# Norms folded into their neighbours, side loads moved to SyncE's queue: a two-block float32 kernel on one core

## The chip, the core and the metric

The kernel runs on one core of a Trainium2 chip. A core has a matmul engine (TensorE, PE in the rows; its weight loads are PEld), VectorE (DVE), ScalarE (ACT), GpSimd (POOL) and SyncE (SP), and 16 DMA engines that move data between main memory and the core's on-chip memory. The engines run their own instruction streams and meet at semaphores. The matmul engine adds up in eight banks. The metric is device time in microseconds of one execution, as the median of several runs.

## What is computed

A sequence of 256 tokens of width 1024 goes through two layers of a first block, a norm, an SSD/GLA layer, an attention layer and a last norm, all in float32. What matters here are the norms and what modulates them:

```
for l in range(2):
    mod = silu(c) @ ada_w[l] + ada_b[l]              # 6 x 1024 values per layer
    sh1, sc1, g1, sh2, sc2, g2 = split(mod, 6)
    h = rmsnorm(x, norm_mix[l]) * (1 + sc1) + sh1
    y = mixers(h @ w_in[l])                          # gating | stick-breaking attention
    x = x + g1 * concat(rmsnorm(ya), rmsnorm(yb)) @ w_out[l]
    h = rmsnorm(x, norm_ffn[l]) * (1 + sc2) + sh2
    x = x + g2 * experts(h, h @ peer_wq[l])
x = rmsnorm(x, final_norm)
x = x + ssd_gla(rms_norm(x, even_norm)); x = x + attention(rms_norm(x, odd_norm))
return rms_norm(x, final_norm_2)
```

## The kernel before

x stands in `x_fm` with features on partitions: 8 chunks of 128 features by 256 tokens; a norm's result goes to `h_fm` in the same layout. The program is a row of stages. Each is a `Block` with one instruction stream per engine and ends at a barrier of all engines (`stage_maker`); nothing of a stage starts before everything of the one before has ended. The stages of one layer of the first block are norm1, in1, mixing, norm_y, out1, norm2, prepare_router, query, experts. Behind layer 1 follow norm_final, norm3, in2, SSD and GLA stages, out2, norm4, in3, causal, moba, out3, norm5.

A norm stage (`norm`, L225) squares the chunks on ScalarE (L246), adds them over the partitions with a matmul by ones (L261), forms mean and reciprocal root (L270 VectorE, L249 ScalarE, L274 VectorE), scales chunk by chunk (L277) and, where there is a shift, adds it on ScalarE (L253). SyncE starts the first two weight groups of the next projection beside it (`start_loads`, L218).

A projection (`project`, L282) runs over units of two 128-feature groups (or one 128-token tile) by 8 input chunks; weight groups of 2 MB come through a ring of four slots in SyncE's queue (L322). The product of a unit is L350 or L340 on the matmul engine, its evacuation is on ScalarE (L395) or VectorE (L399; with the residual sum into x_fm L409 or L407). In in1 ScalarE first issues four loads for the gating (L425 to L428).

Layer 0 also computes the modulation of both layers: 96 side loads of 0.5 MB (`side_loads`, L176) go out in GpSimd's queue into five slots, and VectorE multiplies each by silu(c) and adds up along the row (`side_sums`, L187). 16 are in setup, 32 in in1, 12 in mixing, 14 in out1, 22 in query. In in1, out1 and query most of them stand behind the evacuations.

In mixing VectorE copies the last four chunks of y out of the banks (L558), behind values products (L508, L511) that wait for ScalarE's exponentials (L593). prepare_router transposes h_fm and the router's keys (L749, L753) and copies them. The experts stage ends with the sum into x_fm by chunks on VectorE (L1248). The causal stage builds a mask on GpSimd (L2041); L1649 is the attention's first product.

## Time and profile before

| | us |
|---|---|
| median of three runs | 2559.53 (2558.49 to 2559.82) |
| the profiled execution | 2562.83 |
| its span, first to last instruction | 2561.1 |
| matmul engine busy | 2194.0 (86%) |
| VectorE busy | 1223.0 (48%) |
| ScalarE busy | 492.7 (19%) |
| GpSimd busy | 522.1 (20%) |

A row of the profile names an engine, a line of the kernel and an operation. Times of rows are of the one profiled execution. In the order of time, "idle before" at a row's end is the time in which its engine did nothing ahead of it, and what ended that. A float32 product of 256 columns shows as two records of the matmul engine. The matmul engine's clock is granted at one of two levels, 1.2 or 2.4 GHz, shown as 0.50 and 1.00.

### The profile page before, as it was taken

The page shows a single profiled execution, that of the slowest core. Times are in us where ns is not written, and L with a number is a line of the kernel's source. Part 1 is how long each engine was busy: PE and PEld are TensorE (multiplying, and loading weights), DVE is VectorE, ACT ScalarE, POOL GpSimd, SP SyncE. Part 2 cuts the span into 40 slices and gives each one's busy share as a digit, 9 for nine tenths or more (in the row PEclk, how much of TensorE's full clock was granted, in tenths as well). Part 3 has the DMA queues.
Part 4 walks back from the last instruction along what each step waited for, and adds up shares of the span by engine and source line. Part 5 has one row for each costly group of instructions (what it writes and reads, how often), then busy time and mean ns, then how long its engine had stood idle before and what let it go on. Part 6 is the DMA issues. An engine that isn't in the chain of part 4 may idle for free. (4 is left out here: it accounts for less than half of the span.)

```text
span 2561.1 us, 28992 instructions
## 1 busy us (share of the span) xinstructions
PE 2194.0 (86%) x11288; PEld 1511.9 (59%) x11288; DVE 1223.0 (48%) x2510; ACT 492.7 (19%) x1132; POOL 522.1 (20%) x523
## 2 busy tenths in 40 slices
PE   1955989888899999978898999999997997468987
PEld 1734868677753334746776777633334865357765
DVE  4555477788654441131278788444422203541033
ACT  1030021266500000131111466200001002210022
POOL 3211102455343320000012555233300000000000
PEclk9978989999999999988999999999997998669989
DMA  7846568799899993313368999799973420033310
GB/s 280 326 151 226 208 234 321 281 391 389 310 405 424 423 407 144 132 66 134 121 229 308 364 391 401 294 423 424 423 306 115 148 84 1 1 132 128 135 66 17
DMA packets 165545, 625.14 MB, mean 244 GB/s; under 512 B 16816, under 2 KB 26704, under 8 KB 132512
## 3 DMA queue, kind: packets, MB, share of 16 engines
q1 hardware_dynamic: 94880, 369.17, 37.2%
q0 software_dynamic: 69120, 251.69, 25.3%
q10 hardware_dynamic: 1408, 2.43, 0.3%
q8 instruction: 90, 1.47, 0.2%
q14 instruction: 47, 0.39, 0.0%
HBM read 621.35 MB, written 1.05 MB: 243 GB/s over the span
## 5 line engine op out<-in xcount | busy, mean ns | idle before, releaser
L350 PE MATMUL bank<-h_fm,big 128*128 128x256 f32 x2208 | 500.2, 390 | 70.8 <-PEq L90 70.8
L350 PEld LDWEIGHTS bank<-h_fm,big 128*128 128x128 f32 x2208 | 432.5, 196 | 137.8 <-issue 76.0
L895 PE MATMUL bank<-big,h_fm 128*128 128x256 f32 x2048 | 467.2, 383 | 0.0
L956 PE MATMUL bank<-big 128*128 128x512 f32 x1024 | 456.3, 598 | 0.0
L895 PEld LDWEIGHTS bank<-big,h_fm 128*128 128x128 f32 x2048 | 385.7, 193 | 50.0 <-issue 0.8
L855 POOL DMA_INDIRECT big<-in_peer_u,fetch x192 | 231.4, 1205 | 653.6 <-DMA fetch<-fourth 398.0
L956 PEld LDWEIGHTS bank<-big 128*128 128x128 f32 x1024 | 189.4, 190 | 266.4 <-issue 266.3
L855 POOL DMA_INDIRECT big<-in_peer_v,fetch x192 | 209.1, 1089 | 356.5 <-DVE big L1128 112.7
L1116 DVE SCALAR_TENSOR_TENSOR big<-big,h_tok 128x1024 f32<-128x1024 f32 x128 | 152.9, 1224 | 39.0 <-DMA big<-in_peer_u,fetch 32.1
L399 DVE COPY big<-bank 128x512 f32<-128x512 f32 (+2 forms) x38 | 25.0, 657 | 288.6 <-PE bank L350 201.1
L261 PE MATMUL bank<-big,ones 128*128 128x256 f32 x192 | 62.7, 498 | 100.9 <-ACT big L246 100.9
L881 PE MATMUL bank<-big,h_fm 128*32 128x256 f32 x2048 | 130.1, 411 | 16.9 <-DMA big<-in_peer_ut 16.8
L187 DVE SCALAR_TENSOR_TENSOR big<-big 128x1024 f32<-128x1024 f32 x96 | 114.3, 1222 | 52.8 <-DMA big<-in_ada_t 41.5
L1058 ACT ACTIVATE big<-big,weight_t,neg_weight_t 128x128 f32<-128x128 f32 x320 | 132.0, 483 | 2.7
L946 PE MATMUL bank<-big,h_tok 128*128 128x128 f32 x640 | 92.4, 291 | 40.0 <-DVE h_tok L1167 23.9
L1128 DVE SCALAR_TENSOR_TENSOR big<-big,dots 128x1024 f32<-128x1024 f32 x62 | 79.7, 1285 | 98.1 <-DMA big<-in_peer_v,fetch 97.5
L1128 DVE SCALAR_TENSOR_TENSOR logit<-big,dots,logit 128x1024 f32<-128x1024 f32 x62 | 79.7, 1285 | 92.0 <-DMA big<-in_peer_v,fetch 91.2
L964 PE MATMUL bank<-big 128*32 128x512 f32 x1024 | 123.1, 598 | 0.0
L261 PEld LDWEIGHTS bank<-big,ones 128*128 128x128 f32 x192 | 48.3, 258 | 113.7 <-ACT big L246 104.0
L340 PE MATMUL bank<-big,h_fm 128*128 128x512 f32 (+1 forms) x288 | 114.5, 555 | 0.0
L1102 ACT ACTIVATE big<-bank 128x512 f32<-128x512 f32 x4 | 2.2, 594 | 570.1 <-PE bank L964 570.1
L946 PEld LDWEIGHTS bank<-big,h_tok 128*128 128x128 f32 x640 | 84.5, 203 | 45.8 <-DVE h_tok L1167 27.7
(284 smaller groups left out, 2061.0 us busy)
## 6 DMA issues: line engine op xcount, KB each, us to landing
big<-in_peer_ut SPq DMA_DIRECT2D x128, 1024.0 KB, 7.0
big<-in_peer_v SPq DMA_DIRECT2D x128, 1024.0 KB, 7.8
big<-in_ada_t POOLq DMA_DIRECT2D x96, 512.0 KB, 5.7
big<-in_w_in SPq DMA_DIRECT2D x10, 2048.0 KB, 10.7
big<-in_even_w_in SPq DMA_DIRECT2D x10, 2048.0 KB, 7.8
big<-in_peer_wq SPq DMA_DIRECT2D x8, 2048.0 KB, 10.1
big<-in_odd_w_in SPq DMA_DIRECT2D x8, 2048.0 KB, 8.2
big<-in_w_out SPq DMA_DIRECT2D x4, 2048.0 KB, 10.1
```

The lines of the kernel that those rows point to most:

```text
L187: nc.vector.scalar_tensor_tensor(out=slot, in0=slot, scalar=1.0, in1=m.c_wide, op0=ALU.mult, op1=ALU.mult, accum_out=m.mod_raw[:, n:n + 1] ...
L340: last = nc.tensor.matmul(m.ps[i % 8][:, 0:cols], act_in[:, k, u * P:(u + 1) * P], w[:, k, 0:cols], start=(k == 0), stop=(k == kchunks - 1))
L350: last = nc.tensor.matmul(m.ps[i % 8][:, h * T:(h + 1) * T], w[:, k, f:f + P], act_in[:, k, :], start=(k == 0), stop=(k == kchunks - 1))
L855: nc.gpsimd.indirect_dma_start(out=row(n), out_offset=None, in_=u_rows if n < FETCHES else v_rows, in_offset=bass.IndirectOffsetOnAxis(ap= ...
L881: end = nc.tensor.matmul(m.ps[2][FEW * g:FEW * (g + 1), 0:T], m.h_fm[:, c, FETCHED:P], u_slots[(GROUPS * r + g) % SLOTS][:, c, :], start=( ...
L895: end = nc.tensor.matmul(out, m.h_fm[:, c, P:T], u_slots[(GROUPS * r + g) % SLOTS][:, c, :], start=(c == 0), stop=(c == C - 1), skip_group ...
L946: end = nc.tensor.matmul(m.ps[6 + n % 2][:, k * KEYS:(k + 1) * KEYS], m.hot1[:, n % 2, k, :], m.hot2[:, n % 2, k, :], start=True, stop=True)
L956: end = nc.tensor.matmul(m.ps[6 + x][:], w[:, key, 0:P], v_slots[(U_LOADS + n) % SLOTS][:, j, x * BANK:(x + 1) * BANK], start=(key == 0), ...
L964: end = nc.tensor.matmul(m.ps[3 * x][FEW * q:FEW * (q + 1), :], w[:, key, P:DENSE], v_slots[(U_LOADS + k + q // 2) % SLOTS][:, q % 2, x * ...
L1058: end = nc.scalar.activation(m.hot2[:, n % 2, k, :], m.hot2[:, n % 2, k, :], ACT.Relu, bias=m.weight_t[:, t:t + 1], scale=m.neg_weight_t[: ...
L1116: nc.vector.scalar_tensor_tensor(out=row(n), in0=row(n), scalar=1.0, in1=m.own_rows[n // TURN], op0=ALU.mult, op1=ALU.mult, accum_out=dots ...
L1128: end = nc.vector.scalar_tensor_tensor(out=total, in0=row(n), scalar=weight, in1=total, op0=ALU.mult, op1=ALU.add)
```

## The change

The norms norm1, norm_y, norm2, norm_final, norm3, norm4 and norm5 are taken apart (norm_ssd and norm_gla stay stages). Squares and sums stand at the end of the stage that makes the input: setup, experts, mixing, out1, out2, out3. Mean, root and scaling stand at the start of the projection that reads the result, whose first unit waits chunk by chunk. norm_final and norm3 become one (`TwoNorms`): sums of squares of x and of x times the first gain give both roots. norm5 keeps a stage for scaling and storing. A dummy root (`table_of_roots`) puts ScalarE's table in place at the end of a stage. prepare_router goes into query, behind its second unit; causal goes into in3. The side loads move from GpSimd to SyncE, between the weight groups; there are none in mixing, 20 in out1 and 28 in query, and in projections they stand ahead of each evacuation. The first one or two weight groups of a projection are loaded from the stage before.

```diff
@@ setup @@
             nc.sync.dma_start(m.c_wide, c.to_broadcast([P, D])).then_inc(s.first_side, 16)
+            side_loads(nc, m, sp, SIDE_SLOTS)
             nc.sync.dma_start(m.vecs[:], vectors).then_inc(s.loaded, 16)
             nc.sync.dma_start(m.x_fm[:], x).then_inc(s.loaded, 16)
+            side_loads(nc, m, sp, SIDE_FIRST - SIDE_SLOTS)
+            start_loads(nc, m, m.weight_ring, ahead[0:1])
+            side_loads(nc, m, sp, SIDE_FIRST + SIDE_SLOTS)
+            start_loads(nc, m, m.weight_ring, ahead[1:2], 1)
             sp.wait_ge(s.loaded, 32)
...
+class Norm:
...
+    def sum(self, pe, c, squared):
+        nc, m, k = self.nc, self.m, c % self.width
+        pe.wait_ge(m.sem.squared, squared)
+        nc.tensor.matmul(m.ps[self.bank + c // self.width][:, 0:T], m.ones[:], self.squares[:, c, :],
+                         start=(k == 0), stop=(k == self.width - 1))
...
+    def scale(self, dve):
+        nc, m, s = self.nc, self.m, self.m.sem
+        self.means(dve)
+        for g in range(self.sets):
+            dve.wait_ge(s.norm_root, g + 1)
+            nc.vector.reciprocal(m.norm_rstd[:, g, :], m.norm_root[:, g, :]).then_inc(s.norm_rstd, 1)
+            dve.wait_ge(s.norm_rstd, g + 1)
+            for c in range(g * self.width, (g + 1) * self.width):
+                nc.vector.scalar_tensor_tensor(out=self.dst[:, c, :], in0=self.src[:, c, :], scalar=self.gain[:, c:c + 1],
+                                               in1=m.norm_rstd[:, g, :], op0=ALU.mult, op1=ALU.mult).then_inc(s.norm_scaled, 1)
+
+    def finish(self, act):
+        nc, m, s = self.nc, self.m, self.m.sem
+        for g in range(self.sets):
+            act.wait_ge(s.norm_mean, g + 1)
+            nc.scalar.activation(m.norm_root[:, g, :], m.norm_mean[:, g, :], ACT.Sqrt).then_inc(s.norm_root, 1)
...
@@ project, SyncE @@
+            if late is not None:
+                start_loads(nc, m, ring, [late], 1)
+            if router is not None:
+                router.load()
...
+                    if side is not None:
+                        side_loads(nc, m, sp, side_from + side[0] // 2)
...
+            if following is not None:
+                for n, w in enumerate(following[1]):
+                    if side is not None:
+                        side_loads(nc, m, sp, side_from + side[0] + (2, len(by_engine["dve"]))[n] * side[1])
+                    sp.wait_ge(s.pe_done, sum(len(x[2]) for x in loads[:n + 1]))
+                    start_loads(nc, m, following[0], [w], n)
@@ project, the matmul engine @@
+                if router is not None and i == 2:
+                    router.turn(pe)
...
+                            if head is not None and i == 0 and h == 0:
+                                head.ready(pe, k)
...
+                if tail is not None and i >= 2:
+                    for c in (2 * i - 4, 2 * i - 3):
+                        tail.sum(pe, c, i - 1)
+            if tail is not None:
+                for c in range(C - 4, C):
+                    tail.sum(pe, c, c // 2 + 1)
@@ project, ScalarE @@
             if gating is not None:
                 gating.load(act)
+            if head is not None:
+                head.finish(act)
...
+            if tail is not None:
+                for c in range(0, C, 2):
+                    act.wait_ge(s.dve_done, c // 2 + 1)
+                    tail.square(c, 2)
+                table_of_roots(nc, m)
@@ project, VectorE @@
+            if head is not None:
+                head.scale(dve)
...
             for i in by_engine["dve"]:
+                if side is not None:
+                    side_sums(nc, m, dve, side[1])
                 dve.wait_ge(s.pe_done, i + 1)
                 units[i][5](view(i)).then_inc(s.dve_done, 1)
-                if side is not None:
-                    side_sums(nc, m, dve, side[1])
@@ mixing, the matmul engine @@
             values(2)
+            pe.wait_ge(s.capped, 4)
+            for c in range(4):
+                following.sum(pe, c, 1)
             values(3)
+            for c in range(4, C):
+                following.sum(pe, c, c - 2)
@@ experts @@
+            sp.wait_ge(s.rows_free, 2 * FETCHES)
+            start_loads(nc, m, m.weight_ring, weights)
...
+            for c in range(C):
+                following.sum(pe, c, c + 1)
...
+            for c in range(C):
+                act.wait_ge(s.dve_done, c + 1)
+                following.square(c)
+            table_of_roots(nc, m)
```

The order of instructions shows it at three places. On ScalarE, from the boundary into in1 of layer 0: before (norm1, then in1)

```order
L246 ACTIVATE big<-x_fm 128x512 x4
L249 ACT_TABLE_LOAD
L249 ACTIVATE big<-big 128x256
L253 ACTIVATE h_fm<-h_fm,mod 128x256 x8
L88 UNCONDITIONAL_BRANCH
L354 UNCONDITIONAL_BRANCH
L425 DMA big<-in_ws_t 128x1024
L426 DMA big<-in_gm_vnorm 128x512
L427 DMA big<-in_gm_bs 1x8x128
L428 DMA big<-in_gm_bs 1x8x128
```

and now (setup, then in1; L272 is the root, L276 the shift)

```order
L243 ACTIVATE big<-x_fm 128x512 x4
L88 UNCONDITIONAL_BRANCH
L505 UNCONDITIONAL_BRANCH
L591 DMA big<-in_ws_t 128x1024
L592 DMA big<-in_gm_vnorm 128x512
L593 DMA big<-in_gm_bs 1x8x128
L594 DMA big<-in_gm_bs 1x8x128
L272 ACT_TABLE_LOAD
L272 ACTIVATE big<-big 128x256
L276 ACTIVATE h_fm<-h_fm,mod 128x256 x8
```

The root and the shifts moved behind the four gating loads. On the matmul engine, the end of mixing and out1 of layer 0: before (L261 are the sums of norm_y and norm2)

```order
L508 MATMUL bank<-big 64x256 x2
L511 MATMUL bank<-big 64x128 x2
L508 MATMUL bank<-big 64x256 x2
L511 MATMUL bank<-big 64x128 x2
L88 UNCONDITIONAL_BRANCH
L255 UNCONDITIONAL_BRANCH
L261 MATMUL bank<-big,ones 128x256 x8
L88 UNCONDITIONAL_BRANCH
L325 UNCONDITIONAL_BRANCH
L350 MATMUL bank<-h_fm,big 128x256 x64
```

and now (L673 and L676 are the values products, L248 the sums, L495 the projection)

```order
L673 MATMUL bank<-big 64x256 x2
L676 MATMUL bank<-big 64x128 x2
L248 MATMUL bank<-big,ones 128x256 x4
L673 MATMUL bank<-big 64x256 x2
L676 MATMUL bank<-big 64x128 x2
L248 MATMUL bank<-big,ones 128x256 x4
L88 UNCONDITIONAL_BRANCH
L462 UNCONDITIONAL_BRANCH
L495 MATMUL bank<-h_fm,big 128x256 x48
L248 MATMUL bank<-big,ones 128x256 x2
L495 MATMUL bank<-h_fm,big 128x256 x16
L248 MATMUL bank<-big,ones 128x256 x6
```

The sums moved between products, and one stage went. On SyncE, setup and in1 of layer 0: before

```order
L146 DMA big<-in_c 128x1024
L147 DMA vecs<-in_vectors 128x246
L148 DMA x_fm<-in_x_fm 128x2048
L88 UNCONDITIONAL_BRANCH
L231 UNCONDITIONAL_BRANCH
L218 DMA big<-in_w_in 128x8x512 x2
L88 UNCONDITIONAL_BRANCH
L313 UNCONDITIONAL_BRANCH
L322 DMA big<-in_w_in 128x8x512 x3
```

and now (L188 are the side loads, L229 and L451 weight groups; from SyncE's third instruction on)

```order
L188 DMA big<-in_ada_t 128x1024 x5
L146 DMA vecs<-in_vectors 128x246
L147 DMA x_fm<-in_x_fm 128x2048
L188 DMA big<-in_ada_t 128x1024 x6
L229 DMA big<-in_w_in 128x8x512
L188 DMA big<-in_ada_t 128x1024 x10
L229 DMA big<-in_w_in 128x8x512
L88 UNCONDITIONAL_BRANCH
L434 UNCONDITIONAL_BRANCH
L451 DMA big<-in_w_in 128x8x512 x2
L188 DMA big<-in_ada_t 128x1024 x12
L451 DMA big<-in_w_in 128x8x512
```

The weight groups stand between side loads, in one queue with them.

## Rows read from the trace of the kernel before

**Rows 1.** Order of time, layer 1, experts' end to in1: start, duration in us, engine, line.
```profile
1011.37 3.23 DVE L1248 SCALAR_TENSOR_TENSOR x_fm<-bank,mod,x_fm 128x256 f32<-128x256 f32 x8 [4.75 <-PE bank L1015]
...
1015.59 2.19 ACT L246 ACTIVATE big<-x_fm 128x512 f32<-128x512 f32 x4 [9.18 <-PEq L90]
...
1021.72 0.42 DVE L270 TENSOR_SCALAR big<-bank 128x256 f32<-128x256 f32 x1 [7.13 <-PE bank L261]
...
1022.63 1.75 DVE L274 RECIPROCAL big<-big 128x256 f32<-128x256 f32 x1 [0.48 <-ACT big L249]
1024.41 3.26 DVE L277 SCALAR_TENSOR_TENSOR h_fm<-x_fm,gain,big 128x256 f32<-128x256 f32 x8
...
1029.24 16.55 PE L350 MATMUL bank<-h_fm,big 128*128 128x256 f32 x64 [7.56 <-PEq L90]
...
1031.00 0.66 ACTq L428 DMA_DIRECT2D big<-in_gm_bs  x1
```
**Rows 2.** Order of time, layer 1, mixing to out1: a table load, the end of mixing.
```profile
1104.46 1.28 ACT L585 ACT_TABLE_LOAD   x1
...
1105.75 0.84 ACT L585 ACTIVATE big<-big 128x768 f32<-128x768 f32 x1
...
1129.30 0.65 PE L508 MATMUL bank<-big 128*64 128x256 f32 x4 [0.72 <-ACT big L593]
...
1130.24 0.42 DVE L558 COPY big<-bank 128x256 f32<-128x256 f32 x1 [1.17 <-PE bank L511]
...
1145.98 30.02 PE L350 MATMUL bank<-h_fm,big 128*128 128x256 f32 x128 [8.23 <-PEq L90]
```
**Rows 3.** Order of time, layer 1, out1's last residual sum to query.
```profile
1176.04 0.88 DVE L409 SCALAR_TENSOR_TENSOR x_fm<-bank,mod,x_fm 128x256 f32<-128x256 f32 x2 [6.03 <-PE bank L350]
...
1178.62 3.72 PE L261 MATMUL bank<-big,ones 128*128 128x256 f32 x16 [2.61 <-ACT big L246]
...
1185.59 3.30 ACT L253 ACTIVATE h_fm<-h_fm,mod 128x256 f32<-128x256 f32 x8 [2.34 <-DVE h_fm L277]
...
1189.90 1.94 PE L749 MATMUL bank<-ident,h_fm 128*128 128x128 f32 x8 [7.57 <-PEq L90]
...
1194.77 45.49 PE L350 MATMUL bank<-h_fm,big 128*128 128x256 f32 x202 [1.43 <-PEq L90]
```
**Rows 4.** Order of time, end of layer 1's experts and first product of in2.
```profile
1941.68 3.23 DVE L1248 SCALAR_TENSOR_TENSOR x_fm<-bank,mod,x_fm 128x256 f32<-128x256 f32 x8 [4.75 <-PE bank L1015]
...
1974.21 65.15 PE L350 MATMUL bank<-h_fm,big 128*128 128x256 f32 x288 [7.02 <-PEq L90]
```
**Rows 5.** Order of time, around norm4, the attention's first product, norm5's mean.
```profile
2344.67 0.41 DVE L407 TENSOR_TENSOR x_fm<-bank,x_fm 128x256 f32<-128x256 f32 x1
...
2357.52 57.74 PE L350 MATMUL bank<-h_fm,big 128*128 128x256 f32 x256 [7.02 <-PEq L90]
...
2473.65 0.93 PE L1649 MATMUL bank<-big 64*128 64x128 f32 x8 [3.30 <-PEq L90]
...
2551.96 0.42 DVE L270 TENSOR_SCALAR big<-bank 128x256 f32<-128x256 f32 x1 [5.78 <-PE bank L261]
```
**Rows 6.** Order of time, layer 0: setup, in1, the end of in1, query.
```profile
20.62 1.23 DVE L187 SCALAR_TENSOR_TENSOR big<-big 128x1024 f32<-128x1024 f32 x1 [4.80 <-DMA big<-in_ada_t]
...
59.69 16.63 PE L350 MATMUL bank<-h_fm,big 128*128 128x256 f32 x64 [7.56 <-PEq L90]
...
134.72 0.53 POOL L176 DMA_DIRECT2D big<-in_ada_t  x1 [0.62 <-DVE big L187]
...
141.49 1.23 PE L480 MATMUL bank<-big 64*128 64x256 f32 x4 [10.08 <-PEq L90]
...
261.75 57.74 PE L350 MATMUL bank<-h_fm,big 128*128 128x256 f32 x256 [1.43 <-PEq L90]
```
**Rows 7.** Side loads' landing; a stretch (window, length, engines' busy, clock, DMA share, GB/s).
```profile
DMA to landing us min/median/max: 3.4/5.7/12.9
...
1182.40:1190.00 7.60, 0.10 (x1) 0.13 (x2) 5.41 (x10) 3.72 (x9) 0.00 (x0) 0.64 1.05 407
```

More of the change, by code:

```diff
@@ L91, in stage_maker, with setup @@
     return stage
-def setup(nc, m, stage, x, vectors, c):
+def setup(nc, m, stage, x, vectors, c, first, ahead):
     s = m.sem
@@ L209, with start_loads @@
 AHEAD = 2
[L212 to L215 removed]
+def start_loads(nc, m, ring, weights, at=0):
+    for n, w in enumerate(weights, at):
         kchunks = w.shape[0] // P
[L217 removed]
+        slot = ring[n].rearrange("p (k n) -> p k n", k=kchunks)
         nc.sync.dma_start(slot[:, :, 0:w.shape[1]], w.rearrange("(k p) n -> p k n", p=P)).then_inc(m.sem.started[n], 16)
[L221 removed]
+        m.starts[n] += 1
@@ new lines, in last_norm, with _ @@
+def last_norm(nc, m, stage, norm, store):
+    s = m.sem
+    with stage("norm5") as block:
+        @block.sync
+        def _(sp):
+            for c in range(0, C, 2):
+                sp.wait_ge(s.norm_scaled, c + 2)
+                nc.sync.dma_start(store[:, c:c + 2, :], norm.dst[:, c:c + 2, :]).then_inc(s.stored, 16)
+            sp.wait_ge(s.stored, 16 * C // 2)
+        @block.scalar
+        def _(act):
+            norm.finish(act)
+        @block.vector
+        def _(dve):
+            norm.scale(dve)
@@ L226, in norm @@
+def norm(nc, m, stage, name, src, dst, chunks, gain, width=None, ahead=None):
     s = m.sem
@@ L278, in _, with project @@
                                                    in1=m.rstd[:, g, :], op0=ALU.mult, op1=ALU.mult).then_inc(s.scaled, 1)
-def project(nc, m, stage, name, act_in, kchunks, loads, ring, beside=None, side=None, gating=None):
+def project(nc, m, stage, name, act_in, kchunks, loads, ring, beside=None, side=None, gating=None,
+            head=None, tail=None, late=None, following=None, router=None, pool_work=None):
     s = m.sem
@@ L1886, in first_block @@
     groups = lambda w, order: [columns(w, n * GROUP, GROUP) for n in order]
-    norm(nc, m, stage, "norm1", m.x_fm, m.h_fm, C, gain(0), chunk(0), ahead=groups(w_in, (0, 1)))
     a = m.a = carve(m, {
@@ L1909, in first_block @@
         (columns(w, n * G, G), "feature", [residual(nc, m, 4 * n + 2 * u, chunk(2)) for u in range(2)]) for n in range(2)], m.weight_ring,
-            side=(2, 3, None) if side else None)
-    norm(nc, m, stage, "norm2", m.x_fm, m.h_fm, C, gain(1), chunk(3), ahead=groups(w_q, (0, 1)))
+            side=(4, 4, None) if side else None, head=norm_y, tail=norms[1],
+            following=(m.query_ring, groups(w_q, (0, 1))))
     m.a = a = routing_memory(m)
-    prepare_router(nc, m, stage, one("peer_k1", "l k n -> (l k) n"), one("peer_k2", "l k n -> (l k) n"))
     w = w_q
```

280 lines of the change are left out of this document (180 added, 100 removed).

## The prediction

> **What bounds the kernel now.** I read the engine shares first: the matmul engine is busy 86% of the span, so a saving must come from its idle stretches. I then followed the order of time around every place where it idles. They are nearly all stage ends around a norm. In layer 1 the last residual sum ends at 1014.60 (1011.37 + 3.23), and the first product of the next projection starts at 1029.24 [rows 1]: 14.6 us in which the matmul engine only adds squares. Between the two lie a stage boundary of 1.0 us (1014.60 to 1015.59), squares, sums, mean, root, reciprocal, scaling, shifting and another boundary. The same gap is 15.3 us for the norm of y [rows 2], 17.9 us for norm2 with the router's stage [rows 3], 29.3 us for the two norms before the second block [rows 4], 12.4 us for norm4 [rows 5]. The second view is the same order of time in layer 0: from the first product of in1 to that of query it takes 202.1 us (59.69 to 261.75), in layer 1 165.5 us (1029.24 to 1194.77) [rows 1, 3, 6]. The 36.5 us of difference are the side sums of the modulation on VectorE, and stage ends of 6.8 us (GpSimd's last issue at 134.72, the next stage at 141.49) where others take 1.0 [rows 6]: the software queue's loads land in 5.7 us at the median [rows 7], and 5.7 + 1.0 is that end. So GpSimd's stage end waits for its transfers to land.
>
> Does SyncE's? That decides the second half of the change. In the norm2 stage of layer 1 the transfers run at 407 GB/s and full share over all of 1182.40 to 1190.00, and the next stage starts at 1189.90 [rows 3, 7]. Its last shift ends at 1188.9. The boundary passed in 1.0 us with 2 MB in flight, so SyncE doesn't wait.
>
> **One norm with a shift, before layer 1's in1.** x is ready at X. ScalarE squares the last chunk (+0.46), the table load follows (+1.28) and the dummy root (+0.2): X + 1.95. The sums on the matmul engine follow by chunks and end at X + 1.0, hidden. Boundary: X + 2.95. In the new in1, ScalarE issues the four gating loads ahead of the root: 2.45 us (the stage starts at 1029.2, the last issue ends at 1031.66) [rows 1]. Those were hidden under products and are now on the path. Then root 0.45, reciprocal 1.79 until the first scaling starts (1022.63 to 1024.41), first chunk 0.45, its shift 0.45: X + 8.6. Later chunks come each 0.41 us, and a product of one chunk takes 0.43 at full clock, so scaling is ahead of products. Saved: 14.6 - 8.6 = **6.0**.
>
> **The norm of y (layer 1).** Four sums of squares, 0.46 us each (3.72 for 16 passes, two a chunk [rows 3]), now stand in front of the last values product; 0.7 us of idle ahead of it takes some (1129.30 [rows 2]), and I charge 1.45. ScalarE's squares stand ahead of its Exp table load, which moves behind them; that delay, 0.6 us, is parallel to the 1.45. Tail 1.95, boundary 1.0, then mean 0.42, root 0.47, reciprocal 1.8, first chunk 0.45: 3.2. Y + 6.1 + 1.45 against 15.3 (1130.66 to 1145.98): **7.8**. The second set's reciprocal comes 3.4 us after the first; four products at half clock take 3.4 too, so it costs nothing.
>
> **Norm2 and the router (layer 1).** The sums of chunks 0 and 1 stand between units 2 and 3: +0.9. The root table is already in place, so no load: X + 0.6 (square) + 1.0 (sums) + 1.0 + 3.7 = X + 6.2. The ten transposes and the stage around them leave the gap, but the transposes, 2.2 us at full clock, go into query's unit stream. 17.9 - 6.2 - 0.9 - 2.2 = **8.6**.
>
> **The two norms before the second block.** ScalarE makes 16 squares of 0.41 us behind the residual, ending at X + 3.8; table and root make it X + 5.3, boundary 6.3. VectorE then does two means, the combined one, root, one reciprocal, one chunk: 4.2. X + 10.5 against 29.3: 18.8. Had the sums run at half clock (0.85 a sum, 16 of them) they would end at X + 11 and the saving would be 13. The engine is busy to X - 1.5, so I take **18**. The second set, scaling x in place, ends 12 us into in2; the first evacuation is due at 13.6, which covers it, as the squares cover the rest.
>
> **Norm4, the mask and norm5.** 12.4 - 5.7 - 0.9 = **5.9** [rows 5]. The mask's stage goes: the matmul engine idled 3.30 us before the attention where it idles 1.43 between ordinary stages [rows 3, 5], about **1.7**. Norm5's mean starts 5.8 us after x is ready [rows 5] and will at 3.1, less 0.9 for the two sums: **1.8**.
>
> **Layer 0.** Without side sums in mixing and without GpSimd's ends it should take what layer 1 takes: 36.5, and the two norm savings of 7.8 and 8.6: **52.9**. The side sums go into in1 (32), out1 (20) and query (28). In out1 VectorE has 7.9 of scaling, 5 loaded slots at 1.15 and 15 at 1.25, the pace at which 0.5 MB arrive at 407 GB/s: 32.4, beside 33.2 for the products. That is a tie, and its cover is gone if loads are slower (below).
>
> **Setup.** GpSimd issued its second five loads only behind its memsets and masks, so VectorE sat 4.8 us [rows 6]; the stage waited again at its end. Now 11.6 MB (a broadcast row, 16 side loads, x, one weight group) must land before the last sum: 28.5 us at 407 GB/s after a start of 4 to 5, last sum at 33. Gain 0.4, two SyncE issues 0.9, boundary: in1 at 35.1. There the root waits for the four gating loads (2.45) and, this once, its table load (1.28): first product at 35.1 + 6.9 = 42.0 against 59.69: **17.7**. Bounds: 12 if VectorE keeps its 4.8 us of waiting, 20 if the loads overlap more.
>
> **Sum.** 6.0 + 7.8 + 8.6 + 18 + 5.9 + 1.7 + 1.8 + 52.9 + 17.7 = 120.4. The profiled execution took 2562.8 (span 2561.1, 1.7 around it), 3.3 above the median of 2559.5. 2562.8 - 120.4 = 2442.4, and at the median **2439**. I keep the start of a projection at half clock as it is: the clock fell soon after the sums (mean 0.64 over 1182.40 to 1190.00 [rows 7]), and the new gaps of 4.7 us and more still contain such a fall.
>
> A table load lasts 1.28 us here, and the next activation starts 1.29 after it began (1104.46, 1105.75) [rows 2]. The Trainium skill (ScalarE: Activation LUTs, What ACT_TABLE_LOAD costs) adds a drain of 1.38 us and counts 2.66 for each switch, which would speak against this change: six loads that ran beside sums before now stand on the path (both mixing tails, both experts tails, out3's tail, in1 of layer 0). By that page the saving would be 8 us smaller, 2447; by the row it is as summed, and the row decides.
>
> **Rivals.**
> *Side loads starve behind weights.* They share one queue with 2 MB groups, and a group ahead adds 5 us to a landing: 5.7 + 5 = 10.7. Five slots then feed a sum each (10.7 + 1.8) / 5 = 2.5 us. In out1 of layer 0 that is up to 10 us more (only the loads behind the first query group suffer), in query 28 sums end at 69 instead of 61: +18, 2457. For it: SyncE stops at waits for products with side loads behind them. Against: out1 has 17 sums' data ahead of that wait. Chance 0.18. The Trainium skill (DMA: Bandwidth & Descriptors, Queues, rings and completion order) says that an engine alternates between queues packet by packet but takes one queue's descriptors in order; by that rule the two queues of before shared, and now a side load gets nothing until the group ahead is through, which is this rival.
> *The clock stays up.* With sums in the tail and shorter gaps, projections could start at full clock. 64 passes took 16.55 and 128 took 30.02 [rows 1, 2], which fits 0.21 a pass and 3.1 for the start; eight starts: up to -25, 2414. Chance 0.10, since all new gaps are over 4 us.
> *SyncE waits for transfers at stage ends after all.* Setup +9, out1 of both layers +4 and +6: 2458. [rows 7] speaks against it; 0.04.
> *Slower than before.* If the side chain's pace became the bound of all of layer 0, 96 sums would have to reach the experts 50 us beyond the present 321 before the other savings are eaten. With 70 us where VectorE does other work, that is (371 - 70) / 96 = 3.1 us a sum, a landing of 14 us; the longest of 96 was 12.9 [rows 7]. From there on it is 2565 and more. Chance 0.02.
> *The tails don't hide.* If squares and sums queue up behind evacuations, the stage ends grow, and each of nine norms gives back its 2.5 us: 2461. The residual engine and the squaring engine are different and both idle there; 0.03.
>
> **How the numbers follow.** Forecast 2439, chance 0.63, its own spread 2430 to 2451 (setup 12 to 20, the double norm 13 to 19). Range 2422 to 2464: it takes in starvation and SyncE's wait, and leaves out the full clock gain and the slower case. A change within 0.2% (5 us, about what a measurement of this kernel can tell from none) would need 115 of the 120 us to vanish: 0.01. Faster 0.97, slower 0.02.
>
> **What would show it.** In the new profile: side loads on SyncE, and stage boundaries of 1.0 us in layer 0. First product of in1 near 42, of query near 191, the experts' first product near 251 instead of 321. The gaps named above: 8.6, 6.1, 6.2, 10.5, 5.7. On VectorE, waits for in_ada_t in out1 of layer 0 would show starvation; a granted clock of 1.00 at the first products would show the second rival. I am wrong if the gaps stay above 10 us, or if layer 0 from first to first product takes more than 160 us.

## The result, and the profile after

| | us |
|---|---|
| before, on the same chip | 2559.0 (2557.5 to 2559.8, four runs) |
| after | 2467.7 (2464.3 to 2472.3, four runs) |
| ratio | 0.9645, 95% interval 0.9625 to 0.9665 |
| profiled execution of after, its span | 2472.3, 2470.5 |

The change saves 91.3 us. 120.4 were forecast, to 2439 with a range that ended at 2464: right direction, three quarters of the size, outside the range. To see where the rest stayed I cut both spans at the same four points, the first scores product of each experts stage and its last fold product (L868 and L1015 before, L1047 and L1194 after).

| stretch, us | before | forecast | after | missed |
|---|---|---|---|---|
| up to the first experts stage | 321.1 | 250.5 | 260.4 | 9.9 |
| experts, layer 0 | 691.9 | 691.9 | 698.3 | 6.4 |
| between the experts stages | 240.5 | 218.1 | 218.0 | -0.1 |
| experts, layer 1 | 689.8 | 689.8 | 699.9 | 10.1 |
| behind them | 617.7 | 590.3 | 593.9 | 3.6 |

**The gaps at norms closed as worked out.** Order of time in after, around layer 1's in1 and out1, layer 1's query, in2 and in3: start, duration, engine, line, and the idle time before. They answer to [rows 1 to 5].

```profile
957.02 3.23 DVE L1433 SCALAR_TENSOR_TENSOR x_fm<-bank,mod,x_fm 128x256 f32<-128x256 f32 x8 [4.75 <-PE bank L1194]
...
965.08 0.66 ACTq L594 DMA_DIRECT2D big<-in_gm_bs  x1
965.78 0.42 ACT L272 ACTIVATE big<-big 128x256 f32<-128x256 f32 x1 [3.58 <-issue]
...
969.19 16.02 PE L495 MATMUL bank<-h_fm,big 128*128 128x256 f32 x64 [6.96 <-ACT h_fm L276]
...
1070.85 0.42 DVE L728 COPY big<-bank 128x256 f32<-128x256 f32 x1 [2.30 <-PE bank L676]
...
1077.64 23.32 PE L495 MATMUL bank<-h_fm,big 128*128 128x256 f32 x96 [4.93 <-DVE h_fm L265]
...
1108.76 0.88 DVE L575 SCALAR_TENSOR_TENSOR x_fm<-bank,mod,x_fm 128x256 f32<-128x256 f32 x2 [6.89 <-PE bank L495]
...
1116.87 15.58 PE L495 MATMUL bank<-h_fm,big 128*128 128x256 f32 x64 [5.38 <-ACT h_fm L276]
...
1874.97 3.23 DVE L1433 SCALAR_TENSOR_TENSOR x_fm<-bank,mod,x_fm 128x256 f32<-128x256 f32 x8 [4.75 <-PE bank L1194]
...
1888.90 65.31 PE L495 MATMUL bank<-h_fm,big 128*128 128x256 f32 x288 [5.26 <-DVE h_fm L316]
...
2260.27 0.76 DVE L573 TENSOR_TENSOR x_fm<-bank,x_fm 128x256 f32<-128x256 f32 x2 [13.92 <-PE bank L495]
...
2267.28 33.01 PE L495 MATMUL bank<-h_fm,big 128*128 128x256 f32 x145 [4.40 <-DVE h_fm L265]
```

From the end of the row that completes the input to the next first product: 8.9, 6.4, 7.2, 10.7 and 6.3 us, where 8.6, 6.1, 6.2, 10.5 and 5.7 were forecast and 14.6, 15.3, 17.9, 29.3 and 12.4 stood before. The one that is off by more than 0.6 is query's, 7.2 for 6.2. In the first, the root (965.78) starts at once behind the gating loads' issues (965.08 + 0.66): ScalarE's queue is the path, as foreseen.

**In layer 0 the side sums wait behind weight groups.** The same view, setup to query: SyncE's issues, and who waits.

```profile
17.49 0.43 SPq L229 DMA_DIRECT2D big<-in_w_in  x1
18.39 17.28 SPq L188 DMA_DIRECT2D big<-in_ada_t  x10
35.71 0.44 SPq L229 DMA_DIRECT2D big<-in_w_in  x1
37.37 0.38 SPq L451 DMA_DIRECT2D big<-in_w_in  x1
...
174.95 0.43 SPq L229 DMA_DIRECT2D big<-in_peer_wq  x1
176.50 14.38 SPq L188 DMA_DIRECT2D big<-in_ada_t  x8
```
```profile
28.96 1.22 DVE L199 SCALAR_TENSOR_TENSOR big<-big 128x1024 f32<-128x1024 f32 x1 [5.46 <-DMA big<-in_ada_t]
...
34.08 1.23 DVE L199 SCALAR_TENSOR_TENSOR big<-big 128x1024 f32<-128x1024 f32 x1
...
186.74 1.23 DVE L199 SCALAR_TENSOR_TENSOR big<-big 128x1024 f32<-128x1024 f32 x1 [4.80 <-DMA big<-in_ada_t]
...
214.94 1.23 DVE L199 SCALAR_TENSOR_TENSOR big<-big 128x1024 f32<-128x1024 f32 x1 [8.07 <-DMA big<-in_ada_t]
```
```profile
45.07 15.59 PE L495 MATMUL bank<-h_fm,big 128*128 128x256 f32 x64 [23.30 <-ACT h_fm L276]
...
154.93 23.87 PE L495 MATMUL bank<-h_fm,big 128*128 128x256 f32 x96 [4.97 <-DVE h_fm L265]
...
192.03 2.08 PE L248 MATMUL bank<-big,ones 128*128 128x256 f32 x4 [3.74 <-ACT big L243]
199.05 17.09 PE L495 MATMUL bank<-h_fm,big 128*128 128x256 f32 x64 [4.94 <-ACT h_fm L276]
...
260.39 4.82 PE L1047 MATMUL bank<-big 128*128 128x128 f32 x41 [1.72 <-PEq L90]
```

SyncE's stage end doesn't wait: it issues 2 MB at 35.71 and stands in the next stage at 37.37. But in setup and again in out1 a 2 MB group is issued in front of side loads, and the sum that needs the next one waits 5.5 and 4.8 us. Setup's last sum ends at 35.3, where 33 was forecast. In out1 VectorE's last residual sum, its square and the last sums of squares (192.03) come that much later. In1's first product is at 45.1 (forecast 42), query's at 199.1 (191), the experts' at 260.4 (251). The sums wait in in1 (7.4 and 5.5 us) and in query (8.1, at 214.94) too, and there it costs next to nothing: from in1's first product to mixing's it takes 73.1 us in layer 0 and 72.9 in layer 1, and query's products run on without a gap. A wait of a side sum matters in setup and out1 alone, where the stage's last work stands behind it.

**The experts stages are longer, though rounds 8 to 13 hold no changed instruction.** A round is counted from one start of the 64 small products (L1060 in after, L881 before) to the next. These six rounds in layer 0 and in layer 1, after, then before: window, length, busy time of PE, PEld, DVE, ACT and POOL with counts, granted clock, DMA share, GB/s.

```profile
443.25:623.71 180.46, 157.66 (x1118) 129.56 (x1117) 139.27 (x239) 110.63 (x306) 91.01 (x80) 0.93 0.97 375
1360.24:1541.43 181.19, 157.86 (x1117) 129.14 (x1116) 140.04 (x239) 110.45 (x305) 91.75 (x80) 0.93 0.97 374
```
```profile
504.36:678.13 173.77, 152.37 (x1117) 126.76 (x1117) 139.08 (x237) 110.47 (x306) 92.74 (x80) 0.96 0.99 391
1435.01:1606.97 171.96, 153.33 (x1118) 127.34 (x1117) 139.64 (x239) 110.65 (x306) 93.68 (x80) 0.95 0.99 398
```

The same work takes 15.9 us more in the two layers together. TensorE is busy 9.8 us longer for it, at a lower clock, and idle 6.1 us longer. The DMA engines are nearly as occupied as before and move 4 to 6% less per us. Two things that the prediction did not weigh for these stages could do that: where the loads land, and the clock.

### The profile page after: what moved, and what is told of

It is laid out like the page before. It is cut to its first block and busy times, and to the rows that moved or that the text cites. A ratio compares the mean times of both kernels' runs of the same rounds, so it can differ in the third digit from the quotient of the medians.

```text
span 2470.5 us, 28751 instructions
## 1 busy us (share of the span) xinstructions
PE 2180.6 (88%) x11288; PEld 1502.4 (61%) x11288; DVE 1221.6 (49%) x2508; ACT 499.2 (20%) x1158; POOL 463.0 (19%) x427
## 3 DMA queue, kind: packets, MB, share of 16 engines
HBM read 621.35 MB, written 1.05 MB: 252 GB/s over the span
## 5 line engine op out<-in xcount | busy, mean ns | idle before, releaser
L495 PE MATMUL bank<-h_fm,big 128*128 128x256 f32 x2208 | 500.7, 390 | 82.5 <-ACT h_fm L276 40.6
L495 PEld LDWEIGHTS bank<-h_fm,big 128*128 128x128 f32 x2208 | 432.6, 197 | 149.3 <-issue 88.1
L1034 POOL DMA_INDIRECT big<-in_peer_v,fetch x192 | 201.5, 1049 | 377.9 <-DVE big L1313 115.6
L1301 DVE SCALAR_TENSOR_TENSOR big<-big,h_tok 128x1024 f32<-128x1024 f32 x128 | 153.1, 1223 | 53.9 <-DMA big<-in_peer_u,fetch 45.1
L1060 PE MATMUL bank<-big,h_fm 128*32 128x256 f32 x2048 | 135.8, 424 | 20.1 <-DMA big<-in_peer_ut 20.0
L199 DVE SCALAR_TENSOR_TENSOR big<-big 128x1024 f32<-128x1024 f32 x96 | 115.5, 1224 | 45.1 <-DMA big<-in_ada_t 43.0
L1125 PE MATMUL bank<-big,h_tok 128*128 128x128 f32 x640 | 95.9, 298 | 46.1 <-DVE h_tok L1352 40.7
L1060 PEld LDWEIGHTS bank<-big,h_fm 128*32 128x32 f32 x2048 | 71.0, 122 | 78.6 <-issue 48.3
L1283 ACT ACTIVATE big<-bank 128x512 f32<-128x512 f32 x4 | 2.2, 594 | 570.1 <-PE bank L1143 570.1
L561 ACT ACTIVATE big<-bank 128x512 f32<-128x512 f32 x38 | 22.7, 598 | 439.3 <-PE bank L495 414.2
```

Source lines behind the costliest of these rows:

```text
L199: nc.vector.scalar_tensor_tensor(out=slot, in0=slot, scalar=1.0, in1=m.c_wide, op0=ALU.mult, op1=ALU.mult, accum_out=m.mod_raw[:, n:n + 1] ...
L495: last = nc.tensor.matmul(m.ps[i % 8][:, h * T:(h + 1) * T], w[:, k, f:f + P], act_in[:, k, :], start=(k == 0), stop=(k == kchunks - 1))
L1034: nc.gpsimd.indirect_dma_start(out=row(n), out_offset=None, in_=u_rows if n < FETCHES else v_rows, in_offset=bass.IndirectOffsetOnAxis(ap= ...
L1060: end = nc.tensor.matmul(m.ps[2][FEW * g:FEW * (g + 1), 0:T], m.h_fm[:, c, FETCHED:P], u_slots[(GROUPS * r + g) % SLOTS][:, c, :], start=( ...
L1125: end = nc.tensor.matmul(m.ps[6 + n % 2][:, k * KEYS:(k + 1) * KEYS], m.hot1[:, n % 2, k, :], m.hot2[:, n % 2, k, :], start=True, stop=True)
L1301: nc.vector.scalar_tensor_tensor(out=row(n), in0=row(n), scalar=1.0, in1=m.own_rows[n // TURN], op0=ALU.mult, op1=ALU.mult, accum_out=dots ...
```

## The experiments

All were timed beside the kernel before, on four chips; every ratio is to the runs of before on the same chip (medians 2559.0, 2556.5, 2558.3 and 2561.9).

### Where the loads land

The diff adds `m.scrap`, 4 bytes per partition, in front of most other buffers. It takes 32, and `m.big`, where nearly every load goes, begins at byte 64288 instead of 64256, a multiple of 256.

```diff
-    m.scrap = sb("scrap", [P, 1])
     m.ones = sb("ones", [P, P])
...
     m.big = sb("big", [P, 8 * D + KEYS * T])
+    m.scrap = sb("scrap", [P, 1])
```

> The changed kernel with its one new buffer, m.scrap, set up after m.big instead of ahead of m.ones; no instruction is added, taken away or moved. In the changed kernel m.big begins at byte 64288 of the partitions, 32 bytes past a multiple of 256; here at 64256, a multiple of 256, as in the kernel before. Theory 1 (address): the two experts stages of the changed kernel, of which no instruction changed in rounds 8 to 13, took 6.3 and some 11 us longer than before because every load into m.big lands off a multiple of 256 bytes and moves 362 to 399 GB/s where the kernel before had 384 to 409; with the address back they are as before, side and weight loads of layer 0 land sooner as well: 2444 to 2452 us. Theory 2 (order): the experts lost it to the change of order (a wait of TensorE that lets the granted clock fall to 0.90 in a round), whatever the address: 2464 to 2472 us, as the changed kernel.

The next two add such a buffer to the kernel before, of 4 and of 128 bytes; between them the changed kernel once more.

> The kernel before with m.scrap, an unused buffer of 4 bytes per partition, set up behind m.ident: m.big begins 32 bytes later, at 64288, and nothing else differs. Theory 1 (address): rounds 8 to 13 of both experts stages lengthen, 6.3 and 8.7 us or more, and so do waits for loads elsewhere: 2573 to 2582 us. Theory 2 (order): 2559 us, within 0.1%.

> The changed kernel as it is, on the same chip as the others, to be the base of their comparisons. Both theories: 2464 to 2472 us, with experts rounds 8 to 13 at 180 us again in both layers.

> The kernel before with an unused buffer of 128 bytes per partition behind m.ident: m.big begins at 64384, 128 bytes past a multiple of 256. Theory 1 by multiples of 256 (the Trainium skill, DMA: Bandwidth & Descriptors, How a descriptor splits into AXI transactions: a transfer that does not start on a multiple of 256 bytes begins with a transaction from the boundary below): as slow as the shift by 32, 2573 to 2582 us. Theory 1 with a finer grain (64 or 128 bytes suffice): 2559 us. Theory 2 (order): 2559 us as well, so this run tells only together with the shift by 32.

| | median (lowest to highest), us | ratio to before |
|---|---|---|
| changed, as it is | 2465.1 (2459.0 to 2468.5) | 0.9638 (0.9620 to 0.9656) |
| changed, scrap last | 2460.8 (2449.2 to 2467.0) | 0.9617 (0.9591 to 0.9642) |
| before + 32 bytes | 2563.8 (2557.4 to 2570.2) | 1.0019 (1.0002 to 1.0036) |
| before + 128 bytes | 2561.1 (2551.0 to 2572.2) | 1.0018 (1.0000 to 1.0037) |
| before | 2559.0 (2549.0 to 2567.4) | |

Time to landing says it more plainly, where the loads follow each other closely: the gathered rows of the second half of the experts stages, before, changed with scrap last, and before with 32 and with 128 bytes (count and median us).

```profile
big<-in_peer_v,fetch POOLq DMA_INDIRECT x192, 14.8
```
```profile
big<-in_peer_v,fetch POOLq DMA_INDIRECT x192, 14.8
```
```profile
big<-in_peer_v,fetch POOLq DMA_INDIRECT x192, 15.7
```
```profile
big<-in_peer_v,fetch POOLq DMA_INDIRECT x192, 15.7
```

They land after 14.7 or 14.8 us in all ten profiles with whole rows and `m.big` on a multiple of 256, and after 15.7 or 15.8 in all four with it 32 or 128 bytes further. A 2 MB load of out2's weights that goes out first shows less: 7.5 to 8.0 us in the ten, 8.0 to 8.6 in the four. Most other medians overlap. So the shift delays such loads by some 6%, by 32 or by 128 alike. The Trainium skill (DMA: Bandwidth & Descriptors, How a descriptor splits into AXI transactions) says that a descriptor not starting on 256 bytes begins with a transaction from the boundary below; the rows of the shift by 128 agree (15.7, as with 32). But it is worth 2 to 5 us of this kernel, not the 15 to 20 that theory 1 wanted, and at the edge of what these runs can tell from nothing (1.0002 to 1.0036, 1.0000 to 1.0037). Rounds 8 to 13 took 173.8 and 173.7 in the changed kernel this time, 170.2 and 173.4 with scrap last. So their 180 us was in part one execution's own.

### The queue and ScalarE's order

All four on the version with scrap last ("the base"); its first products of in1, out1, query and experts are at 44.3, 153.9, 197.4 and 258.5.

Side loads back on GpSimd, in setup and in the projections of layer 0:

```diff
-            if side is not None:
-                side_loads(nc, m, sp, side_from + side[0] + side[1] * len(by_engine["dve"]))
...
+                if side is not None:
+                    side_loads(nc, m, pool, side_from + side[0] + side[1] * len(by_engine["dve"]))
...
-        nc.sync.dma_start(m.side[n % SIDE_SLOTS], m.ada_t[n]).then_inc(s.side_loaded[n % SIDE_SLOTS], 16)
+        nc.gpsimd.dma_start(m.side[n % SIDE_SLOTS], m.ada_t[n]).then_inc(s.side_loaded[n % SIDE_SLOTS], 16)
```

> The version with m.scrap behind m.big (2460.8 us; first products of layer 0 at 44.3 in in1, 153.9 in out1, 197.4 in query, 258.5 in experts), with one part undone: the side loads are issued by GpSimd again, in setup, in1, out1 and query, and by SyncE no more. Theory 1 (the move of the queue gains what the prediction says: GpSimd's end of a stage waits for the landing of its last side load, SyncE's does not): every stage end behind side loads waits again, some 5 to 8 us at the ends of setup, in1, out1 and query; the sums' waits behind weight groups (5.5 us in setup, 4.8 us in out1) go at the same time; net experts' first product at 268 to 276, time 2470 to 2478 us. Theory 2 (the move loses as much as it gains, since weight groups stand ahead of side loads): experts' first product at 256 to 262, time 2456 to 2464 us.

Weight groups behind the side loads:

```diff
-            side_loads(nc, m, sp, SIDE_FIRST - SIDE_SLOTS)
+            side_loads(nc, m, sp, SIDE_FIRST)
             start_loads(nc, m, m.weight_ring, ahead[0:1])
...
-                        side_loads(nc, m, sp, side_from + side[0] + (2, len(by_engine["dve"]))[n] * side[1])
+                        side_loads(nc, m, sp, side_from + side[0] + len(by_engine["dve"]) * side[1])
```

> The version with m.scrap behind m.big, with SyncE's order changed in two places: in setup the first weight group of in1 is issued behind the sixteenth side load instead of the eleventh, and in out1 both weight groups of query behind all side loads instead of between them. Theory 1 (of the 9.8 us that layer 0 falls short, the waits of VectorE's side sums behind a 2 MB weight group are the largest part): the 5.5 us wait in setup and the 4.8 us wait in out1 go, in1's first product at 39.5 to 41.5, query's 8 to 9 us earlier than 197.4, time 2451 to 2454 us. Theory 2 (the weights come too late instead): the first products wait for their weights as long as the sums did, experts' first product at 256 to 260, time 2458 to 2463 us.

Root ahead of the gating loads, its table loaded in setup:

```diff
+            act.wait_ge(s.squared, C // 2)
+            nc.scalar.activation(m.scrap[:], m.squares[:, 0, 0:1], ACT.Sqrt)
...
-            if gating is not None:
-                gating.load(act)
             if head is not None:
                 head.finish(act)
+            if gating is not None:
+                gating.load(act)
```

> The version with m.scrap behind m.big, with ScalarE's order changed: in1 computes the norm's root ahead of issuing the four gating loads, and setup ends with a square root of one column, so that its table is loaded there. Theory 1 (ScalarE's queue is the path from the mean to the root): the four issues of 2.45 us leave the path in both layers and the table load of 1.28 in layer 0: in1's first product at 40.6 instead of 44.3, the gap at the second in1 6.2 instead of 8.6 us, time 2453 to 2456 us. Theory 2 (something else is late as well, the mean or the weights): under 2 us of gain in all, 2459 to 2462 us.

Both orders:

> The version with m.scrap behind m.big with both orders at once: in setup and out1 SyncE issues the weight groups behind the side loads, in in1 the root stands ahead of the gating loads, and setup loads the root's table. Theory (the two gains lie on different stretches and add): 2460.8 less 12.1 less 7.5, 2441 us, range 2436 to 2447, with in1's first product at 36 to 38. Rival (both work on the same stretch ahead of the first product of layer 0, so that up to 3.7 us are counted twice): 2444 to 2448 us.

| | median, us | ratio | first products: in1, query, experts |
|---|---|---|---|
| base | 2460.8 | 0.9617 (0.9591 to 0.9642) | 44.3, 197.4, 258.5 |
| side loads on GpSimd | 2484.1 | 0.9696 (0.9665 to 0.9727) | 54.7, 222.6, 283.5 |
| weights behind side loads | 2448.7 | 0.9562 (0.9530 to 0.9595) | 39.2, 190.3, 251.2 |
| root first | 2453.3 | 0.9580 (0.9550 to 0.9609) | 40.4, 194.5, 255.2 |
| both orders | 2443.7 | 0.9550 (0.9523 to 0.9578) | 35.4, 185.8, 246.4 |

With side loads on GpSimd, its last issue in layer 0's in1 and the next stage:

```profile
123.21 0.53 POOL L188 DMA_DIRECT2D big<-in_ada_t  x1 [0.62 <-DVE big L199]
```
```profile
129.94 1.23 PE L641 MATMUL bank<-big 64*128 64x256 f32 x4 [3.17 <-PEq L90]
```

Again 6.7 us from the last issue to the next stage, as [rows 6] had it. The move of the queue is worth 23 us by the medians and 20 by the ratios, net of the two waits that it brought (25.0 to the experts' first product). GpSimd's wait is shown. It is not all of the 25.0, and the experts' first product at 283.5 lies beyond the 268 to 276 that I expected: in setup the sums came slower too, most of them after 0.6 to 0.8 us of idle time for their load, so that of 10.4 us at in1's first product some 5 are the stage's end and 5 the slower feed. With the weights behind, the two waits in setup and out1 are gone. The experts' first product is at 251.2, the forecast's 251; that the numbers meet is in part luck, since in1's is at 39.2 where 42 was forecast, and the order is not the one that was forecast. The price: query's first product now waits for its weights.

```profile
180.28 2.92 PE L248 MATMUL bank<-big,ones 128*128 128x256 f32 x12
190.26 10.03 PE L495 MATMUL bank<-h_fm,big 128*128 128x256 f32 x33 [7.06 <-DMA big<-in_peer_wq]
```

With root first, the gap at layer 1's in1 is 6.9 us instead of 8.9, where 6.2 was expected. In layer 0 mean and root stand behind each other, 3.9 us earlier for the first product:

```profile
36.52 0.42 DVE L256 TENSOR_SCALAR big<-bank 128x256 f32<-128x256 f32 x1 [1.62 <-PEq L90]
36.98 0.42 ACT L274 ACTIVATE big<-big 128x256 f32<-128x256 f32 x1 [18.96 <-DVE big L256]
```

Both together are at 2443.7, 17.1 below the base: within the range for adding, and 0.3 from the rival's, so the time doesn't tell the two apart. In1's first product does. At 35.4 it is 8.9 earlier, and 5.1 and 3.9 are 9.0: the gains add. This version beats both kernels.

### What paces the experts stages

> The kernel before as it is, for a second profile on the chip of these runs. If the experts stages of the kernel before are steady, rounds 8 to 13 take 172 to 174 us in both layers as in its first profile; if their length varies from execution to execution whatever the kernel (theory: TensorE waits for rows there, and each wait decides the granted clock of its round), they lie between 170 and 181 us like those of the changed kernel. Time 2559 us.

It took 2557.4 us (2550.6 to 2570.1), ratio 1.0008 (0.9984 to 1.0031); its rounds 8 to 13 lasted 174.0 and 170.7. The "before family" is the kernel before with or without a shifted buffer, the "changed family" every version of the changed kernel. Over all profiles with whole rows and unfilled waits rounds 8 to 13 last 170.7 to 177.0 in the first and 170.2 to 181.7 in the second. Then half of each gathered row, in three kernels (what it leaves out stands in the text of the first):

```diff
-                    out=row(n), out_offset=None, in_=u_rows if n < FETCHES else v_rows,
+                    out=row(n)[:, 0:D // 2], out_offset=None,
+                    in_=(u_rows if n < FETCHES else v_rows).rearrange("e (h n) -> (e h) n", h=2),
```

> The kernel before with the indirect loads of both experts stages fetching 512 numbers of a row instead of 1024 (and not of the right rows; the other half of each buffer is set to zero once per stage): it leaves out half of the rows' traffic and nothing of any engine's work, so what it computes is not the reference. Theory 1 (the experts stages vary from execution to execution because TensorE waits there for VectorE, which waits for rows): rounds 8 to 13 last 160 to 170 us instead of 170 to 182, all executions lie within 5 us of each other instead of 20, and the stage is equally long in all three kernels with half rows. Theory 2 (the variation comes from the granted clock alone, whatever the rows): same lengths and the same spread as with whole rows.

> The changed kernel with m.scrap behind m.big and the same half rows (same parts left out as in the kernel before with half rows). Theory 1: its experts stages are as long as those of the kernel before with half rows within 2 us in each layer, and its saving against that kernel is the sum of what is seen outside the experts stages: 59.7 to 62.6 before the first experts stage, 22.4 between the two, 20 to 23 behind, 103 to 107 us. Theory 2: the saving stays 98 us and the experts stages differ by up to 10 us still.

> The changed kernel itself, with m.big 32 bytes past a multiple of 256, and the same half rows. Theory 1 with the address as a cause that acts through the loads' rate: with half of the rows' traffic the experts stages do not feel it, and the difference to the version with m.scrap behind m.big shrinks from 4.3 us to the 2 or 3 us of the front. If the address costs something else than transfer rate, the difference stays 4 us or more.

2544.8 us (2541.7 to 2552.8), 2447.2 (2439.2 to 2452.4) and 2450.1 (2442.9 to 2455.5), with 2558.3 for whole rows. Rounds 8 to 13 last 170.4 and 167.4, 173.3 and 171.2, 170.2 and 168.4. Half of the rows' traffic is worth 13 us and half of the spread (11 us instead of 23). Theory 1 has the direction right and the sizes not: 160 to 170 us, 5 us of spread, and stages equal within 2 us were expected. The saving between the first two is 97.6, as it was with whole rows (98.2), and 103 to 107 was wanted, which speaks against the rows as the reason why the changed family is longer. It doesn't settle it: in these two profiles 98.5 us are saved outside the experts stages, and the stages' 8.5 us of difference stand against profiled executions 5.2 above and 2.4 below their medians. The third kernel, with the shifted buffers, is 2.9 us behind the second where 2 to 3 was expected, within the intervals.

Last, the clock. A round ends with a wait for its last quad, a group of four small products (eight records). In after:

```profile
503.07 2.07 PE L1125 MATMUL bank<-big,h_tok 128*128 128x128 f32 x8 [3.42 <-DVE h_tok L1352]
505.07 5.57 PE L1060 MATMUL bank<-big,h_fm 128*32 128x256 f32 x64
...
529.11 1.05 PE L1125 MATMUL bank<-big,h_tok 128*128 128x128 f32 x8
...
561.90 1.16 PE L1125 MATMUL bank<-big,h_tok 128*128 128x128 f32 x8 [3.08 <-DVE h_tok L1352]
562.98 3.66 PE L1060 MATMUL bank<-big,h_fm 128*32 128x256 f32 x64
```

Behind the first wait the quad takes 2.07 instead of 1.05 us and the small products 5.57 instead of 3.66, so the clock was 1.2 GHz for a while; behind the last it wasn't. Of the twelve such waits of both stages 10 are followed by a slow quad (1.8 us or more) in after, 7 and 5 in the two profiles of before; the texts below have 9, 6 and 5. What a lower clock costs a round, two rounds of the kernel before with half rows show, columns as above:

```profile
582.87:609.80 26.93, 24.25 (x187) 20.60 (x186) 24.06 (x41) 18.46 (x52) 16.72 (x14) 1.00 0.82 285
637.65:667.39 29.74, 27.05 (x187) 21.85 (x186) 19.47 (x33) 18.30 (x52) 11.89 (x10) 0.90 0.69 244
```

TensorE is idle 2.7 us in both, so the 2.8 us that TensorE is busy longer are the 2.8 by which the round is longer. With whole rows further waits for VectorE come on top. I filled the round's last wait with products, on the version with both orders and on before:

```diff
+                if keep:
+                    pe.wait_ge(s.woven, made["quad", n - 2])
+                    for k in range(keep):
+                        nc.tensor.matmul(m.ps[6 + n % 2][:, 0:T], m.ones[:], m.h_fm[:, k % C, :], start=True, stop=True)
                 pe.wait_ge(s.hot1_ready, n + 1)
```

> The version with both orders (2443.7 us), and in each of rounds 8 to 13 of both experts stages TensorE does ten products of 128x256 with a result that is overwritten, ahead of the wait for the round's last quad (waits of 2.9 to 3.4 us in the traces; ten products are 2.3 us at the full clock). Nothing that is needed changes. Theory 1 (the experts stages are longer in the changed kernel because more of these twelve waits are followed by the lower clock: 9 of 12 in its trace, 5 and 6 in the two of the kernel before; a fall costs about 3 us in the 64 small products and the quad behind it): the falls go, rounds 8 to 13 last 163 to 168 us in both layers, time 2416 to 2428 us. Theory 2 (the rounds are paced by the loads and VectorE, the clock is only what the profile shows beside it): TensorE waits less and finishes no earlier, 2440 to 2450 us.

> The same ten products in the kernel before. Theory 1: its five or six falls of twelve go, 15 to 18 us, 2540 to 2546 us, and its rounds 8 to 13 are as long as those of the version with both orders and the same filling, within 2 us. Theory 2: 2556 to 2562 us.

> As the version with ten products, but five of them (1.1 us), so that 1.8 to 2.3 us of each wait are left. Theory 1: falls come after waits above 2 us and hardly after shorter ones (the waits of 0.4 to 1.8 us in the trace of the changed kernel have none), so most falls go: 2420 to 2434 us. Theory 2: 2440 to 2447 us.

2452.1 (2447.4 to 2455.0), 2563.5 (2557.7 to 2568.8, before 2561.9), and with five products 2439.6 (2430.4 to 2445.8), ratio 0.9516 (0.9486 to 0.9546). With ten, the clock hardly fell, and the rounds were no shorter; layer 0's six rounds, and one of them:

```profile
433.14:607.20 174.06, 171.84 (x1236) 147.89 (x1236) 139.99 (x239) 111.03 (x307) 96.67 (x80) 0.99 0.98 393
```
```profile
465.60:493.93 28.33, 28.33 (x208) 24.35 (x207) 24.28 (x41) 18.47 (x52) 15.06 (x13) 1.00 1.00 396
```

174.1 us at a clock of 0.99, against 174.6 in the version without. But ten products take 4.48 us (I had counted a product once where it shows as two passes), more than the wait. Eight of the twelve rounds last 28.33 us with TensorE busy throughout, and so do ten of twelve in the filled kernel before: there the fill itself sets the pace, 1.4 us above an unfilled round at full clock (26.93). So these two runs do not tell the theories apart.

Five products take 2.32, fit into the wait, and their rounds (174.0, 175.2) have nearly no falls. Over twelve rounds TensorE is busy 324 us; less the fill, which adds 2.2 a round, that is 298, where the version without has 312. It is idle or filling for 51 us, where that has 40. So of some 13 us that the full clock gave back, some 10 came back as waits for VectorE. The expectation of 20 us falls: with whole rows a lower clock is mostly hidden behind waits that would be there anyway, with half rows it isn't. This rests on one profile of each. In time five products are 4 us better by the medians, 9 by the ratios (0.9516 against 0.9550), and the intervals overlap.

## Why the prediction missed, step by step

- **The views and the norm terms** (6.0, 7.8, 8.6 in layer 1, 18 for the double norm): right. Between the experts stages 22.5 us were saved of 22.4; the double norm's gap closed by 18.6. The squares, sums and tables hid where I put them, but for query's gap, 1.0 longer than worked out, and a table load cost its 1.28.
- **SyncE doesn't wait at stage ends, GpSimd does**: right, and shown by undoing it, 20 to 23 us.
- **Setup, 17.7, and layer 0, 52.9**: the step that failed. I counted one weight group among the bytes ahead of the last sum, at 407 GB/s, and called out1 of layer 0 "a tie". Bytes were not enough: VectorE stood idle for 5.5 us while the group landed and then still had five sums of 1.28 us to make, which nothing overlapped, so the last sum ended at 35.3 and not at 33. The queue's order decides: setup gave 14.6 and the stages behind it 46.1; of the 6.8 that these fell short, 4.8 are the wait in out1. The rival of side loads that starve behind weights had the mechanism and the place in out1; it priced it at 18 and gave it 0.18, when the two waits that counted were 10.3 (query's 8.1 us cost nothing). Issuing the groups behind the side loads gives 12 us and brings the experts' first product to the forecast's 251.
- **The gating loads' issues and the table load in front of the root**: priced right (2.45 and 1.28 are 3.7; the version with root first takes 3.9 off in1's first product in layer 0, and 2.0 for 2.45 in layer 1).
- **The experts stages unchanged**: the second step that failed, 16.5 us in the profiled pair and the largest part. Over the profiles with whole rows and no filling, the two stages together take 1374.6 to 1382.3 us in four of the before family and 1377.0 to 1398.2 in seven of the changed one: means 1380.1 and 1386.9. One execution's draw is thus most of the 16.5, and 6.8 are left on the mean. The shifted buffers cost the whole kernel 2 to 5 us, partly here; what remains stays open. In the profiled pair 9.8 of the 15.9 us in rounds 8 to 13 are TensorE's longer busy time at the lower clock and 6.1 its longer waits. With the waits filled by ten products the two families are no longer apart (1384.4 us changed, 1387.4 before, one profile each), so that the clock makes the difference is not excluded; it isn't shown either, and nor is why it should fall more often after the change.
- **What the stretches don't place.** The medians fell short by 29.1 us and, on the second chip, 26.5. Layer 0's 9.9, the 3.6 behind and 6.8 for the experts are 20. A draw of one execution can't stand in a median, so 6 to 9 us of the shortfall have no cause here.
- **Norm4, mask, norm5** (5.9, 1.7, 1.8): the gaps closed (5.4 around norm4, 2.3 in front of the attention), but the attention, with unchanged work, took 1.6 more, and out3 with norm5 took 0.4 more where 1.8 less was forecast. Attention in after and before, columns as above:

```profile
2376.00:2428.00 52.00, 37.61 (x228) 22.88 (x227) 32.06 (x120) 23.75 (x82) 0.00 (x0) 0.76 0.23 82
```
```profile
2468.00:2519.00 51.00, 36.38 (x226) 22.25 (x226) 32.07 (x120) 23.77 (x82) 0.49 (x2) 0.80 0.23 83
```

  The same work on VectorE and ScalarE, a lower clock on TensorE. I had reckoned with the clock staying up as a gain (the second rival); in this stretch it went the other way.
- **The range** was built from my own terms. It had no room for an unchanged stage of 690 us that varies by 10 or more (684.2 to 700.2 over these profiles) and for two terms that fail at once.

## What to carry to other kernels

Two streams of loads in one queue are a schedule: before moving a stream, write down for each large transfer which small ones are issued behind it and who waits for those. Keep a new small buffer behind the large ones that transfers land in, and look at each buffer's start address in a diff; here that was 2 to 5 us. A median over three or four landings says little: compare the single landings, and over several profiles. When a wait is filled with work to test whether it matters, the fill must be shorter than the wait. And when a forecast takes a long stage as unchanged, take its spread over several executions into the range.

## What was unexpected

A shift of a destination by 32 or 128 bytes changed the median landing of gathered rows from 14.8 to 15.7 us, without exception over fourteen profiles. The sums of the untouched norm in the second block ran at either clock, with nothing changed ahead of them in their stage; after and the version with scrap last:

```profile
2104.51 3.72 PE L380 MATMUL bank<-big,ones 128*128 128x256 f32 x16 [2.72 <-ACT big L369]
```
```profile
2081.87 6.34 PE L380 MATMUL bank<-big,ones 128*128 128x256 f32 x16 [2.71 <-ACT big L369]
```

The stretch from the first product behind in2 (L1500) to out2's first took 152.5 us in one, 155.4 in the other.
